# Order of ScalarE's work and the start of the dense sums in a PEER expert layer on one Trainium2 core

## The chip, the cores and the metric

The kernel runs on one core of a Trainium2 chip. TensorE (PE in the profile) multiplies matrices, VectorE (DVE), ScalarE (ACT) and GpSimd (POOL) do the rest, and SyncE (SP) issues plain transfers. Each engine works through its own instruction stream in order and waits for the others by semaphores. The metric is the time of one execution in device microseconds (us); lower is better.

## The reference

The reference is one hybrid decoder layer over 256 tokens of width 2048: sparse attention and a Mamba-2 mixer side by side, a gated merge, and then a PEER layer. The change touches the PEER layer alone:

```python
q = (h @ w_peer_q).reshape(b, s, PEER_HEADS, 2, PEER_KEY_DIM)
sc = jnp.einsum('bshcd,hckd->bshck', q, peer_keys)
# top 16 of each half, top 16 of their sums, over 8 heads: eid, top_s
gate = jax.nn.softmax(top_s, axis=-1)
u = peer_u[eid]                                  # (128 tokens, 8, 16, 2048)
act = jax.nn.gelu(jnp.einsum('bthkd,btd->bthk', u, hb), approximate=False)
vv = peer_v[eid]
out = jnp.einsum('bthk,bthkd->btd', gb * act, vv)
```

Each token picks 16 experts in each of 8 heads out of 16,384, and for each pick one row of 2048 floats is fetched from `peer_u` and one from `peer_v`.

## The kernel before

The first half (about 1350 us) is dense matrix work. The second half is the PEER layer, and it is where the change lies. Its vocabulary:

- A **unit** is one head of one block of 128 tokens, so there are 16 units. A unit has 16 picks, so picks are numbered 0 to 255. U row n and V row n are the gathered tiles of pick n (128 partitions by 2048 floats, one indirect DMA each).
- POOL issues all gathers in one stream. U row n+19 is sent before V row n. U rows go to a ring of 4 slots: U row n needs dot n-4 done (`u_free`). V rows go to a ring of 8 slots: V row n needs PE to have used V row n-8 (`v_free`). The last four V rows, 252 to 255, need PE to be through V rows 244 to 247.
- DVE computes dot n of U row n with the token (`some_dots`, line 1689). In unit v (1 to 7) it also selects the experts of units 2v and 2v+1 between its dots (`top_experts`); the ids come out at line 1676 and count `unit_ids`.
- PE works in **periods** p = 0 to 63. In period p it first multiplies V rows 4p to 4p+3 (line 2358) and then does `beside(p)`.

Experts 14,336 to 16,383 are not gathered (their ids fall out of the gather's bounds). These 2048 are the **dense** experts, 16 blocks of 128, and every token meets them all. For block b PE and ACT work hand in hand in period 2b+1: PE transposes (line 1915), ACT copies the result from PSUM (line 1207), PE multiplies (line 2279), four times over, and at the end ACT takes a gelu (line 1209) and counts `d_taken`. From period 36 PE spreads the gates (line 2309) in eight chunks; DVE multiplies each chunk into the dense activations (`weigh_dense`, line 1775, `GATED_LAG` dots after the chunk's first dot) and counts `a_ready`. Once all eight are in, PE sums the 16 dense V blocks (`dense_sums(i)`, line 2321), one in each period from `DENSE_V_AT` on. SP loads dense block i once block i-2 is through: for U after the last transposes of block i-2 (`ut_full`), for V after `dense_sums(i-2)`.

ACT runs one loop over units u. An iteration holds the dense blocks of periods 4u and 4u+1 (only odd periods have one), `selected(u+1)`, which takes the softmax and spreads the ids of units 2u+2 and 2u+3 and so waits for `unit_ids`, the gelu of unit u+1, and the dense blocks of periods 4u+2 and 4u+3. `selected` has work for u+1 up to 7 alone.

The end: `merge_dense` adds the sums of the first token block to the residual and SP stores them (line 672); `merge_last` does the second block after PE's last V row, and SP stores it (line 676).

Of the kernel before, what the change touches and what calls it, by code (L numbers as in the profile page):

```python
# [22 lines left out]
DENSE = 16  # L23
# [42 lines left out]
def hybrid_block(nc, x, g_norm1, w_in, g_cq, g_ckv, w_uq, w_ukv, g_qn, g_kn, w_iq, w_o_attn,  # L66
# [20 lines left out]
    PH = peer_keys.shape[1]  # L87
# [248 lines left out]
    with ExitStack() as ctx:  # L336
# [150 lines left out]
        def top_units(u):  # L487

            return range(2 * u, 2 * u + 2) if u < 8 else range(0)
# [28 lines left out]
        U_TURNS = D // (TURN * P)  # L518
        CHUNKS = T // CHUNK
        HOTS = CHUNK // HOT  # L520
        PICKS_AT, CHUNKS_AT, DENSE_V_AT = 33, 36, 45
        MERGE_DOT, HOT_DOT, GATED_LAG = 151, 164, 7

        def dense_u(period):

            return period // 2 if period < 2 * DENSE and period % 2 else None
# [324 lines left out]
        def _(act):  # L851
# [274 lines left out]
            def unit_softmax(u):  # L1126
                act.wait_ge(top_ready, u + 1)
                act.activation(gate[:, u, :], pair_v[:, u % 8, :], ACT.Exp, bias=g_max[:, u:u + 1],
                               accum_out=g_sum[:, u:u + 1]).then_inc(gate_exp, 1)

            def spread_ids(u):

                act.wait_ge(unit_ids, u + 1)
                for g in range(4):
                    for i in range(4):
                        ins = act.activation(v_eid[i * GROUP:(i + 1) * GROUP, u, :, g],
                                             eid[g * GROUP:(g + 1) * GROUP, u, 4 * i:4 * i + 4], ACT.Copy)
                ins.then_inc(v_ids, 1)
# [41 lines left out]
            def unit_gelu(u):  # L1180
                if u:
                    spread_gates(u)
                act.wait_ge(u_free, PK * (u + 1))
                for lanes, tokens, g, picks in spread_blocks():
                    ins = act.activation(gelu_s[lanes, u % 2, :, g], dots[tokens, u % 2, picks], ACT.Gelu)  # L1185
                ins.then_inc(gelued, 1)

            def selected(u):

                for v in top_units(u):  # L1190
                    unit_softmax(v)
                    spread_ids(v)
# [18 lines left out]
            def dense_blocks(period):  # L1211
                if dense_u(period) is not None:
                    dense_block(dense_u(period))

            def copy_picks():

                act.wait_ge(picks_turned, 1)
                act.activation(pick_t[:, 0:4, :].rearrange("p c t -> p (c t)"), A[:, 0, :], ACT.Copy).then_inc(picks_back, 1)
                act.activation(pick_t[:, 4:6, :].rearrange("p c t -> p (c t)"), A[:, 1, 0:T], ACT.Copy).then_inc(picks_back, 1)
# [13 lines left out]

            act.wait_ge(spilled, 16 * NT)
            for u in range(UNITS):
                for q in (0, 1):
                    dense_blocks(4 * u + q)
                selected(u + 1)
                if 4 * u + 1 == PICKS_AT:
                    copy_picks()  # L1240
                if u + 1 < UNITS:
                    unit_gelu(u + 1)
                for q in (2, 3):
                    dense_blocks(4 * u + q)
# [636 lines left out]
        def _(pe):  # L1881
# [365 lines left out]
            def turn_h2(r):  # L2247

                if r >= 2:
                    pe.wait_ge(h2_copied, r - 1)  # L2250
                for i in range(2):
                    for t in range(NT):
                        ins = transpose_to(small[:, r % 2, i * T + t * P:i * T + (t + 1) * P],
                                           h2[:, t, (2 * r + i) * P:(2 * r + i + 1) * P])
                ins.then_inc(h2_turned, 1)

            def dense_dots(b):

                def turn_u(c):
                    n = U_TURNS * b + c  # L2260
                    if n >= 2:
                        pe.wait_ge(ut_copied, n - 1)
                    for i in range(TURN):
                        first = (TURN * c + i) * P
                        ins = transpose_to(small[:, n % 2, i * P:(i + 1) * P], dense_raw[:, b % 2, first:first + P])
                    ins.then_inc(ut_full, 1)

                pe.wait_ge(dense_landed[b % 2], (b // 2 + 1) * 16)
                turn_u(0)
                for c in range(U_TURNS):  # L2270
                    n = U_TURNS * b + c
                    if c + 1 < U_TURNS:
                        turn_u(c + 1)
                    pe.wait_ge(ut_copied, n + 1)
                    if c == 0 and b >= 2:
                        pe.wait_ge(d_taken, b - 1)
                    for i in range(TURN):
                        kc = TURN * c + i
                        ins = pe.matmul(pair_d[:, 0, b % 2 * T:(b % 2 + 1) * T], u_t[:, n % 2, i * P:(i + 1) * P],  # L2279
                                        h2_t[:, kc, :], start=kc == 0, stop=kc == KC - 1)  # L2280
                    ins.then_inc(ut_used, 1)

            def turn_picks():

                pe.wait_ge(picks_ready, 1)
                pe.wait_ge(scaled, UNITS)
                pe.wait_ge(merged, 2)
                for c in range(2):
                    for t in range(NT):
                        at = (NT * c + t) * P  # L2290
                        transpose_to(A[:, 0, at:at + P], pick_hlf[:, c, t * PICKS:(t + 1) * PICKS])
                for t in range(NT):
                    ins = transpose_to(A[:, 1, t * P:(t + 1) * P],
                                       gate[:, t * PH:(t + 1) * PH, :].rearrange("p u k -> p (u k)"))
                ins.then_inc(picks_turned, 1)

            def dense_gates(k):

                if k == 0:
                    pe.wait_ge(picks_back, 2)  # L2300
                if k >= 4:
                    pe.wait_ge(a_ready, k - 3)
                pe.wait_ge(hot_gated, k + 1)
                o = (A, B)[k % 4 // 2][:, k % 2, :]
                for j in range(HOTS * k, HOTS * (k + 1)):
                    pe.wait_ge(hot_ready, j + 1)
                    for i in range(HOT):
                        n = (HOT * j + i) % CHUNK
                        ins = pe.matmul(o[:, n * DENSE:(n + 1) * DENSE], hot[:, j % HOT_RING, i, :],
                                        hot_gate[:, k % 2, n, :], start=True, stop=True)  # L2310
                    ins.then_inc(hot_used, 1)

            def dense_sums(i):

                if i == 0:
                    pe.wait_ge(a_ready, CHUNKS)
                pe.wait_ge(dense_landed[i % 2], (DENSE // 2 + i // 2 + 1) * 16)
                for t in range(NT):
                    for c in range(4):
                        ps = ((A, B), (small, pair_d))[t][c // 2]  # L2320
                        ins = pe.matmul(ps[:, c % 2, :], dense_a[:, i, t * P:(t + 1) * P],
                                        dense_raw[:, i % 2, c * BANK:(c + 1) * BANK],
                                        start=t == 0 and i == 0, stop=t == 0 and i == DENSE - 1, skip_group_check=True)
                ins.then_inc(dense_used, 1)

            def beside(period):

                if period == 0:
                    pe.wait_ge(h2_ready, NT)
                    for r in range(KC // 2):  # L2330
                        turn_h2(r)
                    pe.wait_ge(h2_copied, KC // 2)
                if dense_u(period) is not None:
                    dense_dots(dense_u(period))
                if period == 4 * PH - 1:
                    pe.wait_ge(d_taken, DENSE)
                if period == PICKS_AT:
                    turn_picks()
                if 0 <= period - CHUNKS_AT < CHUNKS:
                    dense_gates(period - CHUNKS_AT)  # L2340
                if 0 <= period - DENSE_V_AT < DENSE:
                    dense_sums(period - DENSE_V_AT)
# [51 lines left out]
```

## Time and profile before

| | |
|---|---|
| median of 3 runs | 2600.45 us (2600.41 to 2603.28) |
| the profiled execution | 2600.41 us, span 2598.8 us |
| PE busy | 2033.2 us, 78% |
| DVE busy | 1667.3 us, 64% |
| ACT busy | 915.1 us, 35% |
| POOL busy | 878.8 us, 34% |
| DMA | 746.40 MB, mean 287 GB/s |

The span reaches from the first instruction to the last. The time of the execution is 1.6 us above it. The chain that ended last puts 50% of the span on PE and 29% on DMA: PE for the first half, DMA for the second.

### The profile page before, as it was taken

The numbers are of one execution on the slowest core, as the hardware profiler recorded it, in microseconds if no ns is written. First come the engines' busy times: TensorE is split into PE (matmuls) and PEld (weight loads), VectorE is DVE, ScalarE is ACT, GpSimd is POOL, SyncE is SP. The second block draws the span as 40 slices with busy tenths as digits, with TensorE's granted clock in tenths as the row PEclk, the third lists the DMA queues.
The fourth block names the chain that finished last, engine by engine and source line by source line (L and its number), as shares of the span: only waits on it lengthen the run. The fifth ranks groups of instructions, "written<-read, shape, count | busy, mean of one in ns | idle before, by whom it ended". The sixth has DMA issues, their size and how long they took to land.

```text
span 2598.8 us, 33274 instructions
## 1 busy us (share of the span) xinstructions
PE 2033.2 (78%) x11327; PEld 1511.2 (58%) x11327; DVE 1667.3 (64%) x2540; ACT 915.1 (35%) x1828; POOL 878.8 (34%) x631
## 2 busy tenths in 40 slices
PE   7999999999999999999975455365465278666568
PEld 6899888988988988978962122132232046422222
DVE  5888647766666766775687666666755488644440
ACT  4565555555554554545433133213331110111100
POOL 1400011001001001040044755555665676555662
PEclk9999999999999999999987677677777666688889
DMA  5454566565565566566689999999999999999997
GB/s 182 124 162 129 174 186 190 171 201 182 166 202 186 166 197 187 168 204 206 230 334 392 404 414 387 410 402 392 412 413 404 386 413 409 397 393 409 410 413 278
DMA packets 216630, 746.40 MB, mean 287 GB/s; under 512 B 27600, under 2 KB 62792, under 8 KB 152648
## 3 DMA queue, kind: packets, MB, share of 16 engines
q0 software_dynamic: 75584, 483.52, 46.3%
q1 hardware_dynamic: 140448, 261.36, 31.4%
q8 instruction: 55, 0.90, 0.1%
q14 instruction: 47, 0.39, 0.0%
q10 hardware_dynamic: 496, 0.23, 0.0%
HBM read 806.74 MB, written 4.26 MB: 312 GB/s over the span
## 4 chain that ended last, share of the span: by engine, by line
PE 50%; DMA 29%; POOL 7%; DVE 7%; issue 6%; ACT 1%; POOLq 0%; DVEq 0%; ACTq 0%
DMA u_slots<-in_peer_u_dram,eid 18%; DMA v_slots<-in_peer_v_dram,v_eid 10%; PE accA L1905 4%; PE accA L1907 4%; PE accA L1906 4%; PE accB L1905 4%; PE accB L1907 4%; PE accB L1906 4%; POOL v_slots L807 3%; POOL u_slots L783 3%; DVE dot_junk L1689 2%; PE accB L1899 2%; PE accB L1898 2%; PE accB L1897 2%; PE small L1915 2%
## 5 line engine op out<-in xcount | busy, mean ns | idle before, releaser
L1689 DVE CUSTOM_DVE_ANT_0 dot_junk<-u_slots,h 128x2048 bf16<-128x2048 f32 x240 | 550.0, 2292 | 429.1 <-DMA u_slots<-in_peer_u_dram,eid 416.8
L1256 DVE TENSOR_TENSOR w_lo<-w_raw,w_hi 128x1024 fp32r<-128x1024 f32 (+1 forms) x409 | 508.2, 1252 | 283.8 <-ACT w_hi L859 282.3
L859 ACT ACTIVATE w_hi<-w_raw 128x1024 fp32r<-128x1024 f32 (+1 forms) x420 | 442.2, 1057 | 408.6 <-PE accB L1907 121.5
L783 POOL DMA_INDIRECT u_slots<-in_peer_u_dram,eid x256 | 332.6, 1299 | 461.0 <-DVE dots L1689 302.9
L807 POOL DMA_INDIRECT v_slots<-in_peer_v_dram,v_eid x252 | 413.9, 1643 | 123.6 <-issue 88.8
L2358 PE MATMUL accA<-v_slots,weight 128*32 128x512 f32 x512 | 114.1, 1040 | 319.6 <-DMA v_slots<-in_peer_v_dram,v_eid 301.5
L2358 PE MATMUL small<-v_slots,weight 128*32 128x512 f32 x496 | 115.0, 999 | 198.8 <-DMA v_slots<-in_peer_v_dram,v_eid 198.8
L2358 PEld LDWEIGHTS accA<-v_slots,weight 128*32 128x32 f32 x512 | 21.7, 157 | 378.8 <-issue 378.8
L1185 ACT ACTIVATE gelu_s<-dots 32x4 f32<-32x4 f32 x256 | 52.9, 207 | 463.7 <-DVE dots L1689 460.9
L2358 PEld LDWEIGHTS small<-v_slots,weight 128*32 128x32 f32 x496 | 22.1, 153 | 255.3 <-issue 255.3
L752 POOL TENSOR_TENSOR y_skip<-x_tok,per_head_g 128x512 f32<-128x512 f32 x16 | 24.2, 1529 | 424.1 <-ACT x_tok L1087 424.1
L1207 ACT ACTIVATE u_t<-small 128x512 f32<-128x512 f32 x64 | 36.5, 596 | 336.6 <-PE small L1915 212.9
L1905 PE MATMUL accA<-w_hi,act_hi 128*128 128x512 f32 x352 | 141.5, 402 | 7.1 <-DVE w_lo L1256 3.6
L1897 PE MATMUL accB<-act_hi,w_hi 128*128 128x256 f32 x512 | 145.1, 283 | 2.0 <-ACT ya L1040 1.1
L1898 PE MATMUL accB<-act_lo,w_hi 128*128 128x256 f32 x512 | 144.8, 283 | 0.0
L1899 PE MATMUL accB<-act_hi,w_lo 128*128 128x256 f32 x512 | 144.8, 283 | 0.0
L1907 PE MATMUL accA<-w_hi,act_lo 128*128 128x512 f32 x352 | 138.8, 394 | 0.0
L1906 PE MATMUL accA<-w_lo,act_hi 128*128 128x512 f32 x352 | 138.6, 394 | 0.0
L1905 PE MATMUL accB<-w_hi,act_hi 128*128 128x512 f32 (+1 forms) x352 | 137.6, 391 | 0.0
L1907 PE MATMUL accB<-w_hi,act_lo 128*128 128x512 f32 (+1 forms) x352 | 135.7, 386 | 0.0
L1906 PE MATMUL accB<-w_lo,act_hi 128*128 128x512 f32 (+1 forms) x352 | 135.6, 385 | 0.0
L2279 PE MATMUL pair_d<-h_t,u_t 128*128 128x256 f32 x512 | 120.1, 382 | 5.2 <-ACT u_t L1207 3.1
(420 smaller groups left out, 4568.9 us busy)
## 6 DMA issues: line engine op xcount, KB each, us to landing
w_raw<-in_w_in_dram SPq DMA_DIRECT2D x168, 512.0 KB, 3.6
w_raw<-in_w_in_dram SPq DMA_DIRECT2D x128, 256.0 KB, 3.0
w_raw<-in_w_o_ssm_dram SPq DMA_DIRECT2D x64, 512.0 KB, 4.2
w_raw<-in_w_o_attn_dram SPq DMA_DIRECT2D x32, 512.0 KB, 5.0
w_raw<-in_w_out_dram SPq DMA_DIRECT2D x32, 512.0 KB, 4.7
w_raw<-in_w_peer_q_dram SPq DMA_DIRECT2D x32, 512.0 KB, 5.0
dense_raw<-in_peer_u_dram SPq DMA_DIRECT2D x16, 1024.0 KB
dense_raw<-in_peer_v_dram SPq DMA_DIRECT2D x16, 1024.0 KB
```

The source lines that it names most:

```text
L783: pool.indirect_dma_start(u_slots[:, n % U_RING, :], None, peer_u[0], bass.IndirectOffsetOnAxis(ap=eid[:, u, k:k + 1], axis=0), bounds_che ...
L807: pool.indirect_dma_start(v_slot(n), None, peer_v[0], bass.IndirectOffsetOnAxis(ap=v_eid[:, u, m // 4, m % 4:m % 4 + 1], axis=0), bounds_c ...
L859: act.activation(w_hi[:, slot, :, 0:w], w_raw[:, slot, :, 0:w], ACT.Copy).then_inc(hi_split, 1)
L1256: dve.tensor_tensor(w_lo[:, slot, :, 0:w], w_raw[:, slot, :, 0:w], w_hi[:, slot, :, 0:w].bitcast(F32), ALU.subtract).then_inc(lo_split, 1)
L1689: dve.tensor_tensor_reduce(dot_junk[:, :] if i >= PK else slot, slot, h2[:, u // PH, :], 1.0, 0.0, ALU.mult, ALU.add, dots[:, u % 2, k:k + ...
L1897: pe.matmul(o, wh, ah, start=start and c % 2 == 0, stop=False, skip_group_check=True)
L1898: pe.matmul(o, wh, al, start=False, stop=False, skip_group_check=True)
L1899: ins = pe.matmul(o, wl, ah, start=False, stop=stop, skip_group_check=True)
L1905: pe.matmul(o, ah, wh, start=start, stop=False)
L1906: pe.matmul(o, ah, wl, start=False, stop=False)
L1907: ins = pe.matmul(o, al, wh, start=False, stop=stop)
L2358: ins = pe.matmul(ps[g * GROUP:(g + 1) * GROUP, c % 2, :], weight[:, u % 2, q, g, :], v_slot(n + g)[:, c * BANK:(c + 1) * BANK], start=h = ...
```

## The change

Three numbers and one call move. `selected(u + 1)` goes from behind the dense blocks of periods 4u and 4u+1 to ahead of them; the dense sums start one period earlier; DVE weighs each chunk four dots later; and the period in which PE waits for `d_taken` is written in another way (4 * 8 - 1 and 2 * 16 - 1 are both 31).

```diff
-        PICKS_AT, CHUNKS_AT, DENSE_V_AT = 33, 36, 45
-        MERGE_DOT, HOT_DOT, GATED_LAG = 151, 164, 7
+        PICKS_AT, CHUNKS_AT, DENSE_V_AT = 33, 36, 44
+        MERGE_DOT, HOT_DOT, GATED_LAG = 151, 164, 11
...
             act.wait_ge(spilled, 16 * NT)
             for u in range(UNITS):
+                selected(u + 1)
                 for q in (0, 1):
                     dense_blocks(4 * u + q)
-                selected(u + 1)
                 if 4 * u + 1 == PICKS_AT:
                     copy_picks()
...
-                if period == 4 * PH - 1:
+                if period == 2 * DENSE - 1:
                     pe.wait_ge(d_taken, DENSE)
```

On ACT, at the head of the loop over units, before the change: `u_t` is the copy of the transposes, `dense_a` the block's gelu, `gate` and `v_eid` are the work of `selected`, `gm_s` and `gelu_s` that of the unit's gelu.

```order
L1207 ACTIVATE u_t<-small 128x512 x4
L1209 ACTIVATE dense_a<-pair_d 128x256
L1128 ACT_TABLE_LOAD
L1128 ACTIVATE gate,g_sum<-pair_v,g_max 128x16
L1136 ACTIVATE v_eid<-eid 32x4 x16
L1128 ACTIVATE gate,g_sum<-pair_v,g_max 128x16
L1136 ACTIVATE v_eid<-eid 32x4 x16
L1178 ACTIVATE gm_s<-gate_m 32x4 x16
L1185 ACT_TABLE_LOAD
L1185 ACTIVATE gelu_s<-dots 32x4 x16
```

The same place with the change:

```order
L1128 ACT_TABLE_LOAD
L1128 ACTIVATE gate,g_sum<-pair_v,g_max 128x16
L1136 ACTIVATE v_eid<-eid 32x4 x16
L1128 ACTIVATE gate,g_sum<-pair_v,g_max 128x16
L1136 ACTIVATE v_eid<-eid 32x4 x16
L1207 ACTIVATE u_t<-small 128x512 x4
L1209 ACT_TABLE_LOAD
L1209 ACTIVATE dense_a<-pair_d 128x256
L1178 ACTIVATE gm_s<-gate_m 32x4 x16
L1185 ACTIVATE gelu_s<-dots 32x4 x16
```

The block's copies stand behind both `v_eid` groups in the iterations u = 0 to 6; the number of table loads in an iteration stays two.

On PE, at the end of the program: a piece of the difference, where `dense_raw` is a dense V block and the rows on `u_slots` are period 60.

```order
 L2358 MATMUL small<-u_slots,weight 32x512 x4
 L2358 MATMUL pair_d<-u_slots,weight 32x512 x4
-L2321 MATMUL accA<-dense_raw,dense_a 128x512 x2
-L2321 MATMUL accB<-dense_raw,dense_a 128x512 x2
-L2321 MATMUL small<-dense_raw,dense_a 128x512 x2
-L2321 MATMUL pair_d<-dense_raw,dense_a 128x512 x2
 L2358 MATMUL small<-v_slots,weight 32x512 x4
 L2358 MATMUL pair_d<-v_slots,weight 32x512 x4
```

No dense sum stands behind period 60 any more; all sixteen stand one period earlier, and the first is behind period 44.

## Rows read from the trace of the kernel before

**Rows 1.** The page: DMA engines' busy tenths and GB/s, 40 slices of the span
```profile
DMA  5454566565565566566689999999999999999997
GB/s 182 124 162 129 174 186 190 171 201 182 166 202 186 166 197 187 168 204 206 230 334 392 404 414 387 410 402 392 412 413 404 386 413 409 397 393 409 410 413 278
```

**Rows 2.** Timeline of ACT: start us, us, instruction, [idle before <-releaser]
```profile
1576.94 1.09 ACT L1207 ACTIVATE u_t<-small 128x512 f32<-128x512 f32 x2 [32.08 <-PE small L1915]
...
1595.91 3.48 ACT L1136 ACTIVATE v_eid<-eid 32x4 uint32<-32x4 uint32 x16 [8.13 <-DVE eid L1676]
...
1603.20 3.48 ACT L1178 ACTIVATE gm_s<-gate_m 32x4 f32<-32x4 f32 x16
1606.68 1.28 ACT L1185 ACT_TABLE_LOAD   x1
1607.98 3.48 ACT L1185 ACTIVATE gelu_s<-dots 32x4 f32<-32x4 f32 x16
```

**Rows 3.** Timeline of PE in the same stretch: periods 9 and 10
```profile
1576.25 1.09 PE L1915 MATMUL small<-ident,dense_raw 128*128 128x128 f32 x8
...
1582.02 3.62 PE L2279 MATMUL pair_d<-h_t,u_t 128*128 128x256 f32 x16
1591.70 3.64 PE L2358 MATMUL accA<-v_slots,weight 128*32 128x512 f32 x16 [6.06 <-DMA v_slots<-in_peer_v_dram,v_eid]
1595.09 2.08 PE L2358 MATMUL accB<-v_slots,weight 128*32 128x512 f32 x16
```

**Rows 4.** Timeline of POOL: U row 67 and V row 48
```profile
1598.25 3.06 POOL L783 DMA_INDIRECT u_slots<-in_peer_u_dram,eid  x1 [0.30 <-issue]
1601.61 1.00 POOL L807 DMA_INDIRECT v_slots<-in_peer_v_dram,v_eid  x1 [0.30 <-issue]
```

**Rows 5.** Timeline of DVE: ids (line 1676) and later dots 32, 67, 131
```profile
1419.09 0.19 DVE L1676 SCALAR_TENSOR_TENSOR eid<-part 128x32 uint32<-128x32 f32 x1
...
1440.97 2.29 DVE L1689 CUSTOM_DVE_ANT_0 dot_junk<-u_slots,h 128x2048 bf16<-128x2048 f32 x1 [0.21 <-DMA u_slots<-in_peer_u_dram,eid]
...
1595.69 0.19 DVE L1676 SCALAR_TENSOR_TENSOR eid<-part 128x32 uint32<-128x32 f32 x1
...
1612.19 2.29 DVE L1689 CUSTOM_DVE_ANT_0 dot_junk<-u_slots,h 128x2048 bf16<-128x2048 f32 x1 [2.37 <-DMA u_slots<-in_peer_u_dram,eid]
...
1909.63 0.19 DVE L1676 SCALAR_TENSOR_TENSOR eid<-part 128x32 uint32<-128x32 f32 x1
...
1923.68 2.29 DVE L1689 CUSTOM_DVE_ANT_0 dot_junk<-u_slots,h 128x2048 bf16<-128x2048 f32 x1 [1.77 <-DMA u_slots<-in_peer_u_dram,eid]
```

**Rows 6.** The page, DMA issues and queue shares: dense U loads and the gathers' queue
```profile
q0 software_dynamic: 75584, 483.52, 46.3%
...
dense_raw<-in_peer_u_dram SPq DMA_DIRECT2D x16, 1024.0 KB
```

**Rows 7.** Timeline of the end: PE, POOL (V row 252) and SP's store
```profile
2565.44 1.98 PE L2321 MATMUL accA<-dense_raw,dense_a 128*128 128x512 f32 x4
...
2572.50 1.91 PE L2358 MATMUL small<-v_slots,weight 128*32 128x512 f32 x8
...
2574.99 0.34 SPq L672 DMA_DIRECT2D out_dram<-x_back  x1
...
2577.01 1.00 POOL L807 DMA_INDIRECT v_slots<-in_peer_v_dram,v_eid  x1 [18.24 <-PE pair_d L2358]
...
2586.26 3.63 PE L2358 MATMUL small<-v_slots,weight 128*32 128x512 f32 x8 [4.87 <-DMA v_slots<-in_peer_v_dram,v_eid]
```

**Rows 8.** Busy time by stretches near the end (the last two columns: DMA share, GB/s)
```profile
2560.00:2565.00 5.00, 5.00 (x33) 1.42 (x32) 0.00 (x0) 0.00 (x0) 0.00 (x0) 1.00 0.85 339
2565.00:2570.00 5.00, 5.00 (x15) 2.17 (x12) 0.00 (x0) 0.00 (x0) 0.00 (x0) 1.00 0.12 49
2570.00:2575.00 5.00, 5.00 (x22) 1.59 (x25) 2.35 (x2) 0.00 (x0) 0.00 (x0) 1.00 0.00 0
2575.00:2580.00 5.00, 5.00 (x48) 1.60 (x42) 0.00 (x0) 0.00 (x0) 2.38 (x3) 1.00 0.77 265
```

**Rows 9.** Around the first dense sum: DVE's last weighing and dot 203, PE's period 45
```profile
2248.23 0.68 DVE L1775 TENSOR_TENSOR dense_a<-dense_a,accB 128x512 f32<-128x512 f32 x1
...
2269.70 2.29 DVE L1689 CUSTOM_DVE_ANT_0 dot_junk<-u_slots,h 128x2048 bf16<-128x2048 f32 x1 [2.68 <-DMA u_slots<-in_peer_u_dram,eid]
...
2267.32 3.64 PE L2358 MATMUL small<-v_slots,weight 128*32 128x512 f32 x16 [18.22 <-DMA v_slots<-in_peer_v_dram,v_eid]
```

## The prediction, made before the changed kernel was run

> **What bounds the kernel now.** I read the page's slices first. In the first half the DMA engines are busy five or six tenths of the time; from about the twentieth slice to the last but one they stand at 9 tenths, at some 400 GB/s [rows 1]. So from about 1350 us to the end the time is the bytes to be moved plus whatever time the DMA engines stand idle, and an engine matters only if its lateness lets the queue of gathers run empty. I then read the timelines of the four engines around one iteration of ACT's loop (u = 2, near 1577 to 1612 us), and the last 40 us.
>
> In that iteration PE ends its V rows of period 9 and starts the transposes of dense block 4 at 1576.25, and ACT follows at once at 1576.94 [rows 2, 3]. The last product of the block ends at 1585.64 [rows 3]. Only then does ACT turn to `selected(3)`, which waits for the ids: DVE writes them at 1595.69, and ACT, through with the spreading, starts the next thing at 1603.20 [rows 2, 5]. Nobody was held up by this wait: the block was done 10 us before the ids came.
>
> At the end the picture is another. PE does `dense_sums(15)` from 2565.44 to the start of the next V rows at 2572.50; only after the first two of those is a slot free, and POOL sends V row 252 at 2577.01 [rows 7]. The DMA engines are at 0.12 and 0.00 from 2565 to 2575 [rows 8]. Here PE sets the end.
>
> **Part 1: `selected` ahead of the dense block.** ACT cannot copy the first transposes of the block until the ids are spread. PE's order is fixed: it stands in period 4u+1 until the block is through. I count from the ids (time 0) in iterations u = 0 to 6:
>
> - 7.5 us until ACT is through with `selected` (1595.69 to 1603.20) [rows 2, 5];
> - 8.7 us for the block (1576.94 to 1585.64) [rows 2, 3];
> - 5.5 us for the V rows of period 4u+2, which have long landed (1591.70 to 1597.17) [rows 3]; only their end frees slots;
> - 0.3 us until POOL sends V row 16u+16, the idle time ahead of its instruction [rows 4].
>
> So that V row is sent 22.0 us after the ids. Before the change it is sent 5.9 us after them (1601.61), and since POOL is in order all U rows behind it are late as well [rows 4, 5]. PE would have been asked for block 4u+1 some 26 us before it gets it, but what costs is only what the queue does not cover. The last gather ahead of V row 48 is U row 67; dot 67 starts when it lands, 1612.19, which is 16.5 us after the ids. At u = 6 the same span (dot 131) is 14.1 us [rows 5]. I take their mean, 15.3 us, for u = 1 to 6.
>
> The queue's restart adds the time from an issue to the first bytes. No row shows it alone. V rows 252 and 253 are sent from 2577.01 and PE starts on them at 2586.26, 9.25 us later [rows 7]. A gather has 483.52 MB / 512 = 0.94 MB, 2.3 us at 405 GB/s [rows 1, 6], so two of them leave 4.6 us at most for latency and for the store sent at 2574.99, and zero is the other end. I take the middle, 2.3 us. The Trainium skill, "DMA: Bandwidth & Descriptors", section on the anatomy of one DMA on the gpsimd path, puts the fixed part at about 2.0 us; by it the sum below would be 2 us less. No run here shows that share by itself.
>
> One load moves in our favour. The dense U block that SP sends after the fourth transposes goes later too, from before the ids to after them. Its 1.05 MB take 2.6 us at 405 GB/s; everything up to the ids comes that much earlier, and the load fills 2.6 us of what would be the gap [rows 1, 6]. Bound: 0 if it finds other traffic gone, 2.6 if it is wholly used; I take 2.6.
>
> Idle DMA time in each of u = 1 to 6: 22.0 + 2.3 - 15.3 - 2.6 = 6.4 us, six times 38.4 us. For u = 0 the selection ends earlier in its unit and the cover (dot 32) is 21.9 us [rows 5]: 22.0 + 2.3 - 21.9 - 2.6 is below zero, so nothing. After the gap both rings are empty and refill, and PE finds period 4u+3 landed, so the next iteration starts as before.
>
> ACT's other work in the iteration: after the block come `gm_s` and `gelu_s`, 3.5 us each, and a table load of 1.28 us, so the gelu is done about 7.5 + 9.1 + 1.3 + 7.0 = 24.9 us after the ids, where DVE asks for it behind dot 67, 18.8 us after them [rows 2, 5]. DVE stands 6 us; but the next U row lands at 22.0 + 2.3 + two gathers of 2.3 = 29 us. Hidden by part 1's own gap.
>
> **Part 2: weighing four dots later, dense sums one period earlier.** The last weighing is behind dot 199 at 2248.23; now it is behind dot 203, which starts at 2269.70 [rows 9]. `dense_sums(0)` in period 44 cannot start before 2272.7, and PE's V rows of period 45 behind it go from 2267.32 to about 2280 (7.1 us of sums, the length between 2565.44 and 2572.50) [rows 7, 9]. They free the slots 12 to 13 us late, against some 16 us of queue as above less the restart of 2.3 us. I cost it at 1.5 us, with ends of 0 and 5. DVE gains nothing from the longer lag, since its next dot waits for a landing anyway [rows 9].
>
> **Part 3: the end.** With `dense_sums(15)` ahead of period 60, the 7.1 us of it lie behind period 59 and all that follows on PE moves up, since PE does not wait for V rows there: at 2565.44 the DMA engines have all but emptied their queue, so the V rows that PE wants are in [rows 7, 8]. V row 252 goes at 2569.9 instead of 2577.01. In addition the first store (1 MB, 2.6 us of DMA) goes before those gathers and not just ahead of them at 2574.99 [rows 7]; it gives back 0 to 2.6 us, and I take 1.4. Together -8.5 us, ends -7.1 and -9.7.
>
> **Part 4: the other spelling of period 31** is the same number: 0.
>
> **Sum**, against the profiled execution's 2600.41 us (span 2598.8, 1.6 us around it), which is the median of the runs shown to 0.04 us: 2600.4 + 38.4 + 1.5 - 8.5 = 2631.8 us, 1.2% slower. Its own range: the latency moves it by 2.3 x 6 = 14 us either way, a useless dense load adds up to 15.6, part 2 up to 3.5, u = 0 a few.
>
> **Rivals.**
>
> A. The dense load does not fill the gap and the restart is slow (three or more gathers must be under way before the engines are all busy): 22.0 + 4.6 - 15.3 = 11.3 us in six iterations, 68 us, 2600 + 68 + 1.5 - 8.5 = about 2661. For it: the gap opens with the queue fully empty. Against: the load does move, by the order of its semaphores. Chance 0.15.
>
> B, faster. The rings cover the whole stall. It decides if V row 16u+16 is sent within 15.3 - 2.3 + 2.6 = 15.6 us of the ids, 6.4 us sooner than I count, say because a block that starts with all its transposes ready and period 4u+2 run faster than 14.2 us together. Then only the end is left: 2600.4 + 0 to 1.5 - 8.5 = about 2592.5. Against it: the block is a chain of four turns between PE and ACT, of which only two transposes can be done ahead. Chance 0.08.
>
> C. The stall of part 1 is real but smaller, since DVE's ids come earlier relative to PE once the loop has slipped; half the gaps, 19 us, 2612. For it: the ids hang on dots, which go on while PE stands. Against: POOL ties U row n+19 to V row n. Chance 0.12.
>
> D. The moved calls do nothing because PE never reaches period 4u+1 before the ids: ACT's row at 1576.94 with PE in step excludes it for u = 2 [rows 2]; 2592 too, chance 0.02.
>
> **How the numbers follow.** My forecast has 0.63, A 0.15, B 0.08, C 0.12, D 0.02. Predicted is 2632. The forecast's own range is about 2615 to 2652; to hold 8 in 10 with parts of A and C I take 2609 to 2657. Within 0.2% (5.2 us, about what the measurement can tell from no change) lie only the edges of B and C. Faster 0.08, same 0.03, slower 0.89.
>
> **What would show it.** In the profile after, ACT's `u_t` in the periods 4u+1 for u up to 6 start right behind `v_eid` and not behind PE's transposes, and PE shows a wait for ACT of some 25 us before line 2279 there; the DMA share drops below 0.9 in about six stretches of 10 us near the ids, none after 2000 us; `dense_sums(0)` starts right behind DVE's last weighing; V row 252 follows the first V rows after period 60 with no sums between, and the idle stretch of 10 us near the end shrinks to 3. If the six gaps add up to less than 15 us of idle DMA time, or if PE does not wait for ACT there, I am wrong.

## The result and the profile after

| | before | changed |
|---|---|---|
| median | 2600.43 us (2600.25 to 2603.28, 4 runs) | 2658.31 us (2655.99 to 2663.08, 4 runs) |
| ratio, 95% interval | 1 | 1.0222 (1.0205 to 1.024) |
| profiled execution, span | 2600.41, 2598.8 us | 2656.75, 2655.1 us |

The change costs 57.9 us where 31.4 were forecast, and 2658.3 lies just above the range. The direction and the order of events came as forecast. The sizes of parts 1 and 2 did not.

The page's slices of the changed kernel (the counterpart of [rows 1]: DMA engines' busy tenths, GB/s):

```profile
DMA  5454556566566566566899988898889999999998
...
GB/s 181 120 166 128 178 179 198 165 190 198 166 194 193 165 199 189 164 223 208 286 363 362 400 357 348 342 402 362 327 334 417 398 409 406 401 360 415 410 409 335
```

The same 746.40 MB are moved, but between the twentieth and the thirtieth slice (a slice is 66 us) the rate drops to some 330 to 360 GB/s again and again. From the 31st slice (1991 us) on it is at 398 or more, but for the last and for the 36th, where the first dense sum stands (part 2 below). The next two views are of iteration u = 2, ACT first and then PE (start us, us, instruction, [idle before <-releaser]):

```profile
1602.13 3.48 ACT L1136 ACTIVATE v_eid<-eid 32x4 uint32<-32x4 uint32 x16 [18.02 <-DVE eid L1676]
...
1609.42 1.08 ACT L1207 ACTIVATE u_t<-small 128x512 f32<-128x512 f32 x2
...
1617.27 1.28 ACT L1209 ACT_TABLE_LOAD   x1
1620.11 0.39 ACT L1209 ACTIVATE dense_a<-pair_d 128x256 f32<-128x256 f32 x1 [1.56 <-PE pair_d L2279]
```

```profile
1584.82 1.09 PE L1915 MATMUL small<-ident,dense_raw 128*128 128x128 f32 x8
1610.07 3.78 PE L2279 MATMUL pair_d<-h_t,u_t 128*128 128x256 f32 x8 [24.16 <-ACT u_t L1207]
...
1616.46 3.62 PE L2279 MATMUL pair_d<-h_t,u_t 128*128 128x256 f32 x16
1620.01 1.92 PE L2358 MATMUL accA<-v_slots,weight 128*32 128x512 f32 x16
1621.75 1.90 PE L2358 MATMUL accB<-v_slots,weight 128*32 128x512 f32 x16
```

PE has its transposes at 1585 and stands 24.16 us for ACT, which comes to the block only after the second group of `v_eid`. Before, it waited 0.25 us there, and its first products took 1.99 us (the kernel before, same view):

```profile
1577.59 1.99 PE L2279 MATMUL pair_d<-h_t,u_t 128*128 128x256 f32 x8 [0.25 <-ACT u_t L1207]
```

POOL's rows in the same stretch, and the DMA engines in steps of 2 us (last columns: PE clock share, DMA share, GB/s):

```profile
1605.25 2.59 POOL L783 DMA_INDIRECT u_slots<-in_peer_u_dram,eid  x1 [0.30 <-issue]
1624.54 1.00 POOL L807 DMA_INDIRECT v_slots<-in_peer_v_dram,v_eid  x1 [16.70 <-issue]
```

```profile
1610.00:1612.00 2.00, 1.93 (x5) 1.57 (x6) 1.66 (x2) 0.51 (x2) 0.00 (x0) 0.50 0.98 406
1612.00:1614.00 2.00, 2.00 (x7) 1.53 (x6) 0.00 (x0) 0.00 (x0) 0.00 (x0) 0.50 0.67 270
1614.00:1616.00 2.00, 2.00 (x12) 1.77 (x11) 1.96 (x1) 0.60 (x1) 0.00 (x0) 0.98 0.37 152
1616.00:1618.00 2.00, 2.00 (x13) 1.80 (x12) 0.34 (x2) 1.32 (x2) 0.00 (x0) 1.00 0.35 78
1618.00:1620.00 2.00, 2.00 (x10) 1.49 (x8) 1.28 (x1) 0.56 (x1) 0.00 (x0) 1.00 0.83 336
1620.00:1622.00 2.00, 2.00 (x21) 0.68 (x24) 1.02 (x2) 1.79 (x8) 0.00 (x0) 1.00 0.38 160
1622.00:1624.00 2.00, 2.00 (x24) 0.62 (x20) 0.00 (x0) 1.90 (x10) 0.00 (x0) 1.00 0.00 0
1624.00:1626.00 2.00, 2.00 (x24) 0.55 (x20) 0.00 (x0) 1.88 (x11) 1.16 (x2) 1.00 0.00 0
1626.00:1628.00 2.00, 2.00 (x20) 0.98 (x12) 0.36 (x2) 1.73 (x8) 1.70 (x2) 1.00 0.84 238
```

POOL stands 16.7 us before it can send V row 48. The DMA share is down from 1612 to 1626; over the rows shown, what is missing to 1 adds up to 9.2 us. The hump at 1618 to 1620 is the dense U load, which SP sends in the middle of the gap.

Where the time went, by comparing the same events in both traces: the ids of u = 1 come at 1514.3 us in both; the V rows of period 30, behind iteration u = 6, start at 2040.25 instead of 1980.03 us. That is 60.2 us, lost in six iterations. By the V rows of period 58 the shift has grown to 66.7 us (2595.54 against 2528.86), and the span ends 56.3 us late. So the parts of this trace are +60.2, +6.5 and -10.4 us.

### The profile page after: what moved, and what is told of

It is laid out like the page before. It is cut to its first block, busy times and chain, and to the rows that moved or that the text cites. A ratio compares the mean times of both kernels' runs of the same rounds, so it can differ in the third digit from the quotient of the medians.

```text
span 2655.1 us, 33274 instructions
## 1 busy us (share of the span) xinstructions
PE 2004.8 (76%) x11327; PEld 1508.4 (57%) x11327; DVE 1668.3 (63%) x2540; ACT 915.3 (34%) x1828; POOL 841.4 (32%) x631
## 2 busy tenths in 40 slices
DMA packets 216630, 746.40 MB, mean 281 GB/s; under 512 B 27600, under 2 KB 62792, under 8 KB 152648
## 4 chain that ended last, share of the span: by engine, by line
PE 52%; DMA 25%; issue 7%; DVE 7%; POOL 5%; ACT 3%; POOLq 0%; DVEq 0%; ACTq 0%; SPq 0%
DMA u_slots<-in_peer_u_dram,eid 18%; DMA v_slots<-in_peer_v_dram,v_eid 6%; PE accA L1905 4%; PE accA L1907 4%; PE accA L1906 4%; PE accB L1905 4%; PE accB L1907 4%; PE accB L1906 4%; POOL v_slots L807 3%; PE pair_d L2279 2%; PE accB L1899 2%; PE accB L1897 2%; PE accB L1898 2%; DVE dot_junk L1689 2%; POOL u_slots L783 2%
## 5 line engine op out<-in xcount | busy, mean ns | idle before, releaser
L807 POOL DMA_INDIRECT v_slots<-in_peer_v_dram,v_eid x252 | 401.0, 1591 | 240.0 <-issue 192.2
L783 POOL DMA_INDIRECT u_slots<-in_peer_u_dram,eid x256 | 308.2, 1204 | 436.5 <-DVE dots L1689 312.6
L2279 PE MATMUL pair_d<-h_t,u_t 128*128 128x256 f32 x512 | 133.1, 412 | 178.5 <-ACT u_t L1207 178.5
L2358 PE MATMUL accA<-v_slots,weight 128*32 128x512 f32 x512 | 91.9, 852 | 224.5 <-DMA v_slots<-in_peer_v_dram,v_eid 206.3
L2358 PE MATMUL small<-v_slots,weight 128*32 128x512 f32 x496 | 107.7, 953 | 183.2 <-DMA v_slots<-in_peer_v_dram,v_eid 183.2
L2279 PEld LDWEIGHTS pair_d<-h_t,u_t 128*128 128x128 f32 x512 | 102.2, 208 | 196.0 <-ACT u_t L1207 182.3
```

The lines of the kernel that those rows point to most:

```text
L783: pool.indirect_dma_start(u_slots[:, n % U_RING, :], None, peer_u[0], bass.IndirectOffsetOnAxis(ap=eid[:, u, k:k + 1], axis=0), bounds_che ...
L807: pool.indirect_dma_start(v_slot(n), None, peer_v[0], bass.IndirectOffsetOnAxis(ap=v_eid[:, u, m // 4, m % 4:m % 4 + 1], axis=0), bounds_c ...
L2358: ins = pe.matmul(ps[g * GROUP:(g + 1) * GROUP, c % 2, :], weight[:, u % 2, q, g, :], v_slot(n + g)[:, c * BANK:(c + 1) * BANK], start=h = ...
```

## The experiments

Each kernel is the one before with the edit shown. Ratios are those of the timed runs with their 95% intervals.

**The parts apart.** First the move alone, as in the diff of the change:

```diff
+                selected(u + 1)
                 for q in (0, 1):
                     dense_blocks(4 * u + q)
-                selected(u + 1)
```

> The kernel before with only selected(u+1) moved ahead of the dense blocks. Theory 1 (the move lets the gathers' queue run dry once in each of the iterations u = 1 to 6, which the changed kernel's trace shows as 60 us by period 30): +60 us, about 2660, and the last V rows as before. Rival (part of the 58 us comes from the dense sums or the lag, the move costs what was forecast): +38 us, about 2638.

Measured: 2664.25 us, ratio 1.0238 (1.0217 to 1.0258), that is +62 us. The move alone costs all of the loss. By the medians it costs somewhat more than the whole change, but the two intervals overlap. The 60 us of the first theory lie inside the interval, the forecast's 38 us outside.

```diff
-        PICKS_AT, CHUNKS_AT, DENSE_V_AT = 33, 36, 45
-        MERGE_DOT, HOT_DOT, GATED_LAG = 151, 164, 7
+        PICKS_AT, CHUNKS_AT, DENSE_V_AT = 33, 36, 44
+        MERGE_DOT, HOT_DOT, GATED_LAG = 151, 164, 11
```

> The kernel before with only the dense sums from period 44 and the lag of 11 dots, so 'selected' stands where it stood. If the changed kernel's trace divides rightly (about +5 us near 2300, -10 us at the end): -5 us, about 2595. By the forecast's terms (+1.5, -8.5): -7 us. If the end's gain exists only because the changed kernel ran later in other ways: 0 or slower.

Measured: 2594.53 us, 0.9977 (0.9969 to 0.9986), -5.8 us. The numbers alone make the kernel faster, and +62 and -6 add up to the change's +58 within the intervals.

```diff
-        PICKS_AT, CHUNKS_AT, DENSE_V_AT = 33, 36, 45
+        PICKS_AT, CHUNKS_AT, DENSE_V_AT = 33, 36, 44
```

> The kernel before with the dense sums from period 44 and the lag of 7 dots as it was. The last weighing (2248.9) is then in before period 44's V rows end (2249.1), so PE does not wait and only the end's gain is left: -8.5 to -10 us, about 2591. Rival (the dense V loads one period earlier, not the weighing, hold the first sum up): some 5 us of wait stay, -5 us, as with the lag of 11.

Measured: 2590.58 us, 0.9961 (0.9948 to 0.9975), -9.7 us: the time that the expectation had, about 2591, and not the rival's -5 us. But PE does wait, 2.8 us, and its releaser is the one that the rival named, the load of the dense V block. (DVE's last weighing ends at 2245.54 here, before the sum.) PE's rows of this kernel at the first sum, and of the kernel with both numbers:

```profile
2243.66 1.92 PE L2358 MATMUL pair_d<-v_slots,weight 128*32 128x512 f32 x16
2248.33 1.95 PE L2321 MATMUL accA<-dense_raw,dense_a 128*128 128x512 f32 x4 [2.76 <-DMA dense_raw<-in_peer_v_dram]
```

```profile
2270.02 3.78 PE L2321 MATMUL accA<-dense_raw,dense_a 128*128 128x512 f32 x4 [23.20 <-DVE dense_a L1775]
```

2.8 us for the load against 23.2 us for the weighing. The two medians differ by 3.9 us (twelve runs from 2591.65 to 2596.23 against six from 2587.8 to 2592.19): that is the price of the longer lag once the sums start at 44.

```diff
-        MERGE_DOT, HOT_DOT, GATED_LAG = 151, 164, 7
+        MERGE_DOT, HOT_DOT, GATED_LAG = 151, 164, 11
```

> The kernel before with only the lag of 11 dots, the sums from period 45. The last weighing comes at 2272.7 instead of 2248.9, as PE's V rows of period 45 end at 2272.9: no wait, 0 us. Rival (the lag costs or gains by itself on DVE): a difference over 2 us.

Measured: 2599.28 us, 0.9999 (0.999 to 1.0008): no difference. The lag costs only together with the earlier sums.

**What in the move costs.** Is it the wait for the ids or the order and the table loads?

```diff
+                for v in top_units(u + 1):
+                    unit_softmax(v)
                 for q in (0, 1):
                     dense_blocks(4 * u + q)
-                selected(u + 1)
+                for v in top_units(u + 1):
+                    spread_ids(v)
```

> The kernel before with only the softmax of both units ahead of the dense block; the spreading of the ids stays behind it. The softmax waits for the best scores, which DVE has at about 1575 us in iteration u = 2, before PE asks for the block at 1576. If the wait for the ids is the whole cost of the move: 0 us, within 2 us. If the order on ACT or its table loads cost something by themselves: some of the 60 us remains, over 5 us.

Measured: 2600.53 us, 0.9999 (0.999 to 1.0009): nothing. ACT's rows of it at u = 2:

```profile
1574.19 0.29 ACT L1128 ACTIVATE gate<-pair_v,g_max 128x16 f32<-128x16 f32 x1
...
1576.27 1.08 ACT L1207 ACTIVATE u_t<-small 128x512 f32<-128x512 f32 x2 [1.70 <-PE small L1918]
...
1582.17 1.28 ACT L1209 ACT_TABLE_LOAD   x1
```

The table load stands inside the block as in the changed kernel, and ACT is ready 1.7 us before PE. The softmax ahead of the block and the moved table load are free. The whole cost is in the rest of the call: the wait for the ids, and the spreading of the ids that comes behind it, which keeps ACT from the block until 7.5 us after the ids (1601.91, line 1676, to 1609.42 in the changed kernel).

```diff
             for u in range(UNITS):
+                if u == 3:
+                    selected(u + 1)
                 for q in (0, 1):
                     dense_blocks(4 * u + q)
-                selected(u + 1)
+                if u != 3:
+                    selected(u + 1)
```

> The kernel before with 'selected' ahead of the dense blocks in the one iteration u = 3. If each gap is a loss of its own: one sixth of 60 us, +10 us (2610), and one stretch of low DMA share near 1700 us. If the loss builds up from one iteration to the next (in the changed kernel the shift grew from 6 us at u = 1 to 15 us at u = 6): less, about +6 us. If a single gap is caught up later: 0.

Measured: 2611.65 us, 1.0044 (1.003 to 1.0057), +11 us. One gap costs a sixth of the whole, so each is a loss of its own and nothing is caught up. In its trace one stretch stands out:

```profile
1680.00:1690.00 10.00, 8.39 (x32) 7.08 (x33) 4.66 (x5) 3.89 (x10) 0.00 (x0) 0.67 0.45 161
1690.00:1700.00 10.00, 10.00 (x82) 4.33 (x80) 2.61 (x4) 7.56 (x34) 2.85 (x3) 1.00 0.42 149
1700.00:1710.00 10.00, 4.25 (x12) 3.32 (x12) 6.23 (x26) 1.19 (x2) 7.87 (x8) 0.68 0.99 381
```

0.45 and 0.42 leave 11.3 us of the twenty idle, about the measured loss.

**How much stall the queue covers.** Three kernels delay the block, in iterations u = 1 to 6, by less than `selected` does: ACT waits for a dot near the ids, and `selected` stays behind the block.

```diff
+                if top_units(u + 1):
+                    act.wait_ge(u_free, PK * u + 32)
                 for q in (0, 1):
                     dense_blocks(4 * u + q)
                 selected(u + 1)
```

> The kernel before, but in iterations u = 0 to 6 ACT waits for dot 16u+31 ahead of the dense block of period 4u+1 (the ids come right after this dot, so the block starts about 7.5 us sooner than behind 'selected', and V row 16u+16 is sent some 15.1 us after the ids instead of 22.6). Theory A of the cover (the queue covers until its last gather lands, 16.5 us after the ids; restart 1.8, the late dense load gives 2.6 back): no idle time, 0 us. Theory B (the DMA engines run dry one after another, on average some 12.5 us after the ids): 15.1 + 1.8 - 2.6 - 12.5 = 1.8 us in six iterations, +11 us.

> The same with ACT waiting for dot 16u+32, which ends 4.7 us later, so V row 16u+16 is sent some 19.8 us after the ids. Theory A: 19.8 + 1.8 - 2.6 - 16.5 = 2.5 us in six iterations, +15 us. Theory B: 6.5 us in six iterations, +39 us. The step from the dot before is 4.7 x 6 = 28 us by B, 15 by A.

(PK * u + 33 in the second.) Measured: 2634.89 us, 1.0125 (1.0109 to 1.0141), and 2663.96 us, 1.0237 (1.0217 to 1.0257). In the expectations, theory A lets the queue cover a stall until its last gather lands, and theory B some 4 us less. Both times are far above either theory, because both expectations forgot iteration u = 0. There the ids come after dot 26, and waiting for dots 31 and 32 is another and longer stall: from the ids of u = 0 to those of u = 1 these kernels take 111.1 and 114.6 us, the kernel before 95.2. Without this, 19 and 44 us are lost in the other six, against B's 11 and 39 and A's 0 and 15. A is out; B is short as well. The third left u = 0 alone (`if u and top_units(u + 1)`, PK * u + 31):

> The kernel before with ACT waiting for dot 16u+30 ahead of the dense block of period 4u+1, in iterations u = 1 to 6 alone (in u = 0 the ids come after dot 26, so a wait for a late dot there is a stall of another length). The block starts some 4.7 us before the ids and V row 16u+16 goes some 11 us after them. If the queue covers a stall until about 12.8 us after the ids and every us beyond costs a us (the line through the iterations u = 1 to 6 of the runs so far: sent at 16.0, 20.7 and 23.2 us, lost 3.2, 7.4 and 10.0 us each): 0 us. If there is no such point and the loss grows from the start (straight from no loss at 3 us to 3.2 us at 16 us): 2 us in six iterations, +12 us.

Measured: 2610.98 us, 1.0035 (1.0021 to 1.0048), +9 us. So there is no sharp point at 12.8 us. The straight line from the start gives +12 us, which this kernel alone does not exclude (its interval ends at 12.5), but continued it would give only about half of what the later doses cost. From the traces, means over u = 1 to 6 (the loss is the time from the ids of u = 1 to the V rows of period 30, less the 465.7 us of the kernel before, divided by six; the other seven kernels here in which nothing delays the block have 464.4 to 465.8 us, so a loss is good to about 0.2 us):

| kernel | V row 16u+16 sent after the ids | lost in an iteration |
|---|---|---|
| before | 3.2 us | 0 |
| wait for dot 16u+30 | 12.8 us | 1.9 us |
| wait for dot 16u+31 | 16.0 us | 3.2 us |
| wait for dot 16u+32 | 20.7 us | 7.4 us |
| changed | 23.2 us | 10.0 us |

The curve bends: 0.2 us lost for each us of delay up to 13, 0.4 up to 16, 0.9 up to 21, and about 1 for 1 beyond. It also divides the cost of the move. With the wait for dot 16u+31, just ahead of the ids, the block starts as the ids come, and 3.2 us are lost; with the spreading ahead of the block as well it is 10.0 us, so the spreading adds 6.8. The DMA engines between 1500 and 1980 us (DMA share, GB/s last) for the kernel before, the kernel that waits for dot 16u+30, the one that waits for 16u+31, and the changed one, in this order:

```profile
1500.00:1980.00 480.00, 248.45 (x1360) 128.73 (x1358) 306.31 (x554) 135.04 (x498) 277.54 (x196) 0.75 1.00 405
```

```profile
1500.00:1980.00 480.00, 242.82 (x1346) 134.56 (x1347) 300.21 (x550) 131.19 (x482) 302.01 (x194) 0.75 0.98 395
```

```profile
1500.00:1980.00 480.00, 235.03 (x1344) 137.68 (x1344) 299.46 (x558) 130.20 (x480) 296.81 (x188) 0.74 0.96 387
```

```profile
1500.00:1980.00 480.00, 211.26 (x1216) 118.86 (x1220) 279.72 (x523) 125.05 (x465) 227.51 (x171) 0.72 0.88 355
```

A share of 0.98 is 10 us idle in 480, 0.96 is 19 and 0.88 is 58; the table has 12, 19 and 60 us lost.

**Is more to be had at the end?**

```diff
-        PICKS_AT, CHUNKS_AT, DENSE_V_AT = 33, 36, 45
+        PICKS_AT, CHUNKS_AT, DENSE_V_AT = 33, 36, 43
```

> The kernel before with the dense sums from period 43. At the end V row 252 can go another 7 us sooner, of which the queue there can use about 6 (in the kernel with the sums from 44 the DMA engines stand idle 5.8 us between 2550 and 2570). At the start the first sum waits in period 43 for DVE's last weighing and the first dense V load (about 2249), ahead of V rows that landed at 2240, so slots come free about 15 us late: 0 to 4 us. Together 2585 to 2590. If the wait at the start outruns the queue as in the changed kernel: about 2592.

Measured: 2591.22 us, 0.9962 (0.9948 to 0.9975). No better than a start at 44, and nearer to the 2592 of a wait that outruns the queue than to 2585 to 2590. In its trace the DMA engines stand idle 4.2 us between the V rows of periods 42 and 50, with the start at 44 0.8 us.

```diff
-                if 0 <= period - DENSE_V_AT < DENSE:
-                    dense_sums(period - DENSE_V_AT)
+                late = period - DENSE_V_AT          # DENSE_V_AT = 44
+                for i in range(late + min(max(late - 1, 0), 1), late + min(max(late, 0), 1) + 1):
+                    if 0 <= i < DENSE:
+                        dense_sums(i)
```

> The dense sums from period 44 with the lag of 7, and two of them (1 and 2) in period 45, so that the last stands behind period 58. PE has 15 us of idle time before the next V rows land there, so the second sum is covered, and the end is as with a start at 43 without its stall: 6 us below the 2590.6 of one sum a period, about 2585. If the end is by then set by the landing of V rows 244 and 245: 2588 to 2590.

> The same with two sums in periods 45 and 46, so that the last stands behind period 57. The second pair ends at 2307.4, ahead of the next V rows at 2309.6. PE is then free for V rows as they land; the DMA engines' idle time at the end is used up, so at most 2 us below the kernel with two sums in one period, and the same if landings set the end.

(2 in place of the two 1 as upper bounds in the second.) Measured: 2589.22 us, 0.9952 (0.9939 to 0.9966), and 2586.39 us, 0.9947 (0.9933 to 0.996). Two sums in each of two periods give the fastest kernel of the study, 14 us below the kernel before; against the plain start at 44 the intervals overlap, so the step from there is likely but not shown. V row 252 goes at 2561.4 in the second and at 2567.7 with the plain start. The second's DMA share around it:

```profile
2555.00:2560.00 5.00, 5.00 (x44) 1.50 (x38) 0.00 (x0) 0.00 (x0) 1.05 (x2) 1.00 0.74 306
2560.00:2565.00 5.00, 5.00 (x26) 1.49 (x24) 0.00 (x0) 0.00 (x0) 2.94 (x3) 1.00 0.94 342
2565.00:2570.00 5.00, 4.50 (x23) 1.32 (x20) 0.00 (x0) 0.00 (x0) 2.00 (x2) 1.00 0.99 390
```

No stretch is at zero any more. Here the landings set the end, as the rivals in these expectations had it: V row 252 goes 3.1 to 6.3 us sooner in these kernels, but the span ends 24.8 us (two sums in one period) and 23.3 us (in two) after it, where the plain start at 44 has 21.1. With two sums in two periods PE waits for V rows to land three more times after 2565 us (0.5, 1.4 and 0.7 us).

## Why the prediction was right and wrong

**What bounds the kernel, and the mechanism of part 1: right.** Time in the second half is bytes plus idle DMA time. PE waits for ACT in the periods 4u+1, slots come free late, POOL sends late, the queue runs dry once in each of six iterations, and u = 0 costs next to nothing (the ids of u = 1 come at 1514.3 us as before; from those of u = 0 it is 96.7 us instead of 95.2). ACT's gelu was hidden as forecast: DVE stood 6.5 us for it at u = 2 (until 1627.54), but the next dot had to wait for its U row until 1633.77. The marks named were there: `u_t` behind `v_eid`, a wait of 24 us against the 25 forecast, no loss after 2000 us but for the first sum.

**The price of a gap: wrong, 10.0 us and not 6.4.** Two terms of its sum were mis-sized.

The first is the cover, and this is the step that failed: I took the queue to be full until its last gather lands, which dot 67 marks (15.3 us after the ids as a mean). At u = 2 the changed kernel has that landing at 16.8 us after the ids, where it was expected. But the row that counts is the DMA share, and it is at 0.67 from 1612, 10 us after the ids, and at 0.37 and 0.35 ahead of that landing. The last landing is the end of the tail, not the start of the idle time. The kernels with a wait for a dot say the same: with V row 16u+16 sent 12.8 us after the ids 1.9 us are lost, and at 16 us 3.2. Put into the forecast's own sum, with the means measured (23.2 sent, 10.0 lost), the cover comes out as 23.2 + 1.8 - 2.6 - 10.0 = 12.4 us and not 15.3. Held against the table, the forecast's own delay of 22.0 us would have cost 8.8 and not 6.4 us: 2.4 us in each iteration, 14 in all.

The second is the delay itself: 23.2 us as a mean and not 22.0, 1.2 us in each and 7 in all. The block took 10.7 us (1609.42 to about 1620.1) and not 8.7. Its first products take 3.78 us where they took 1.99 before, since TensorE comes out of its wait at a granted clock of 0.50, the lower of its two levels (1.2 GHz). The V rows behind it ran 1.8 us quicker for the same reason turned round, 3.6 us at 1.00 against 5.5 [rows 3]. The rest is POOL's restart, 0.9 us behind PE's rows (1623.65 to 1624.54 at u = 2, and the same at four others; 3.3 us at u = 5) and not 0.3. So as means of the six: 2.0 for the block, -1.8 for the rows, 1.0 for POOL. The two terms together: (10.0 - 6.4) x 6 = 22 us, which is the difference between 60.2 and 38.4.

**Restart and dense load: right.** V row 48 is sent at 1624.54, the share is 0.00 up to 1626 and 0.84 in the next 2 us: the engines are at work some 1.8 us after the issue, against the 2.3 taken. (By the single packets of the trace the first starts after 1.6 to 1.7 us in all six gaps, the sixteenth after 2.0 to 2.3.) The Trainium skill's 2.0 us of fixed time ("DMA: Bandwidth & Descriptors", the anatomy of one DMA on the gpsimd path) are not quite this term: there they hold setup and completion together, most of them behind the last byte. In this trace 1.7 us lie ahead of the first packet of V row 48 and only 0.5 us between U row 67's last packet (which ends at 1618.19) and the dot that waited for it (1618.72). The sum, 2.2 us, is close to the Trainium skill's, the division is another, and the measurement decides. The dense load did move into the gap. So rival A, whose 2661 us was the nearest number, had the wrong mechanism: it wanted a slow restart and a load that fills nothing. That its number was so near is chance.

**Part 2: the mechanism right, the size wrong.** PE stood 22.4 us for DVE's weighing:

```profile
2333.71 3.78 PE L2321 MATMUL accA<-dense_raw,dense_a 128*128 128x512 f32 x4 [22.41 <-DVE dense_a L1775]
```

Slots came free some 13 us late (the V rows of period 45 end at 2346.4; those of the kernel before end at 2272.9, which with the shift of 60.2 is 2333.1), since these sums too began on the low clock (9.0 us instead of 7.1). It cost 3.9 us by the two kernels that differ in the lag alone, where 1.5 was taken and 5 was the end. At the spot it cost more: between the V rows of periods 42 and 50 the DMA engines stand idle 6.1 us in the changed kernel and 6.3 with both numbers alone, against 0.4 before and 0.8 with the start at 44 alone. That is most of the 6.5 us between periods 30 and 58. Some of it comes back at the end: from the V rows of period 58 on, the kernel with both numbers idles 10.3 us and the one with the shorter lag 12.0. The term rests on the same cover as part 1, some 14 us of queue up to its last landing, so the same step made it too small; no run tests that apart.

**Part 3: right, -9.7 us (the start at 44 with the lag as it was) against -8.5, and -10.4 in the changed kernel's trace.** The far end of its range was -9.7. The order is as forecast, and of the idle stretch near the end 3.6 us are left, where the forecast had 3 (DMA share in the last column but one, the counterpart of [rows 8]):

```profile
2620.00:2625.00 5.00, 5.00 (x13) 2.14 (x12) 0.00 (x0) 0.00 (x0) 2.00 (x2) 1.00 0.81 315
2625.00:2630.00 5.00, 5.00 (x38) 1.49 (x40) 2.35 (x2) 0.00 (x0) 0.00 (x0) 1.00 0.98 393
2630.00:2635.00 5.00, 5.00 (x48) 1.54 (x41) 0.00 (x0) 0.00 (x0) 1.14 (x2) 1.00 0.49 202
```

V row 252 is sent at 2633.55, 21.6 us before the end of the span; before it was 21.8 [rows 7]. So nearly all of the gain is its earlier sending, and the store that no longer stands ahead of it gave 0.2 us and not 1.4. It is sent 15.0 us behind period 59's V rows (which end at 2618.5) and no longer 23.9, so 8.9 us sooner where the forecast had 7.1.

**Rivals B, C and D** are out. B wanted the rings to cover the stall and D had none. C wanted ids that come earlier once the loop has slipped, but V row 16u+16 is sent 22.1 to 24.5 us after them in all six iterations.

## What to carry to other kernels

When DMA bounds a stretch, price a stall of another engine in idle DMA time: find how long after the last issue the DMA share begins to fall, not when the last transfer lands; here these were some 6 us apart, and six gaps made an error of 14 us of it. An engine that works in order and in turns with another should not be given a wait for a third engine ahead of its share, nor the work behind that wait; here the wait alone would have made a third of the loss, and the 7.5 us of work made the rest. The softmax of the same call, which had no late wait, could be moved at no cost. And take changes apart before judging them: this one hid a gain of 6 us, 10 with the shorter lag, under a loss of 62.

## What the runs showed of the hardware that I had not expected

The queue of gathers does not end at once. After POOL's last issue at 1605.25 the DMA share stays near 1 until 1612, then stands at 0.67, 0.37 and 0.35 for 6 us, and only then does the last row's dot start (1618.72). The same stretch of the changed kernel in slices of 0.6 us, from 1604 to 1628 us (busy tenths, GB/s):

```profile
DMA  9799999999999875543211836999000000000949
GB/s 410 328 410 382 396 410 410 410 410 382 423 410 396 355 300 246 191 178 150 109 55 55 137 123 273 423 423 410 14 0 0 0 0 0 0 0 0 218 150 423
```

What falls is the number of engines at work, not their rate. By the single packets of the trace, a gather's packets of 8 KB take 0.31 to 0.32 us each from 1611 to the last one, while the number of them under way falls from 16 at 1611 to 13 at 1612.5, 10 at 1613, 5 at 1615.5 and 2 at 1616.5. In the six gaps, 5.8 to 8.3 us pass between the last moment with 15 or more gather packets under way and the end of the last packet. Why some engines have more left than others the runs do not show.

TensorE's granted clock fell to 0.50 while it waited for ACT and was back at 0.98 in the stretch from 1614, after some 4 us of work. The two effects, 2.0 us more for the block and 1.8 us less for the rows behind it, nearly cancelled.
